# The last product and low parts of a feed-forward chunk placed among the additions of the down projection

## What was changed

The product and the low part become functions of the chunk and the pair. The last product and the last two low parts of chunk cx+1 no longer end `hidden`; they are issued inside `add` of chunk cx, ahead of its additions 2, 6 and 10. The first chunk of a layer, which has no additions beside it, keeps them at the end, and the last `add` of a layer has none to carry. No instruction is added or removed.

```diff
+                def product(cx, v):
+                    dve.wait_ge(pair_read, 6 * cx + v + 1)
+                    dve.wait_ge(sil_ready, 6 * cx + v + 1)
+                    dve.tensor_tensor(tmpb[:, v % 3, :], tmpb[:, v % 3, :], tmpa[:, v % 3, :],
+                                      ALU.mult).then_inc(h32_ready, 1)
+
+                def hidden_low(cx, par, v):
+                    f, tt = v // 3, v % 3
+                    dve.wait_ge(hh_ready, 6 * cx + v + 1)
+                    dve.tensor_tensor(hl[:, par, f, tt * TW:(tt + 1) * TW], tmpb[:, v % 3, :],
+                                      hh[:, par, f, tt * TW:(tt + 1) * TW].bitcast(F32),
+                                      ALU.subtract).then_inc(hl_ready, 1)
...
                     for v in range(6):
                         if 6 * cx + v >= 3:
                             dve.wait_ge(hl_ready, 6 * cx + v - 2)
                         scale(v)
                         if v >= 1:
-                            product(v - 1)
+                            product(cx, v - 1)
                         if v >= 2:
-                            low(v - 2)
-                    product(5)
-                    low(4)
-                    low(5)
-
-                def add(cx, b):
+                            hidden_low(cx, par, v - 2)
+
+                def add(cx, b, rest=None):
+
                     for u in range(24):
                         mo, tt = u // 3, u % 3
+                        if rest is not None and u == 2:
+                            product(rest, 5)
+                        if rest is not None and u in (6, 10):
+                            hidden_low(rest, (rest - c0) % 2, 4 + (u - 6) // 4)
                         if u % 12 == 11:
...
                 hidden(c0, b0, 0)
+                product(c0, 5)
+                hidden_low(c0, 0, 4)
+                hidden_low(c0, 0, 5)
                 for i in range(0, FCH // 2):
                     for j in range(2):
                         hidden(c0 + 1 + 2 * i + j, b0 + 4 + 12 * i + 6 * j, (j + 1) % 2)
-                        add(c0 + 2 * i + j, b0 + 4 + 12 * i + 6 * j + 4)
+                        add(c0 + 2 * i + j, b0 + 4 + 12 * i + 6 * j + 4, c0 + 1 + 2 * i + j)
                 add(c0 + FCH - 1, b0 + B_FFN - 2)
```

More of the change, by code:

```diff
@@ L1008, in scale @@
                                           ALU.mult).then_inc(pair_read, 1)
[L1010 to L1021, removed]
                     for v in range(6):
```

## The program it belongs to

```python
D_FF = ((8 * D_MODEL + 3 * 256 - 1) // (3 * 256)) * 256      # 2816
...
def _swiglu(x, w_in, w_out):
    gate, up = jnp.split(x @ w_in, 2, axis=-1)
    return (jax.nn.silu(gate) * up) @ w_out
...
        h = h + y
        h = h + _swiglu(_rmsnorm(h, w['norm_ffn_g'][li]), w['ffn_w_in'][li], w['ffn_w_out'][li])
```

## The kernel as it stood

| | before |
|---|---|
| time, median of 3 runs (lowest to highest) | 2952.69 us (2950.7 to 2953.35) |
| profiled execution: its time / its span | 2951.0 us / 2949.2 us |
| TensorE busy, matmuls | 2759.7 us, 94% |
| VectorE busy | 1543.8 us, 52% |
| ScalarE busy | 600.8 us, 20% |
| GpSimd busy | 945.5 us, 32% |
| mean granted TensorE clock | 0.974 |
| chain that ended last | TensorE 81%, VectorE 11% |

### Its profile

How to read it: one execution, slowest core, us unless ns; L and a number is a source line. 1 busy time by engine, 2 the same in 40 slices (tenths; PEclk the granted TensorE clock), 3 DMA queues, 4 the chain that set the end, 5 groups by cost and what they waited for, 6 DMA issues and landing times.

```text
span 2949.2 us, 40946 instructions
## 1 busy us (share of the span) xinstructions
PE 2759.7 (94%) x17240; PEld 2695.2 (91%) x17240; DVE 1543.8 (52%) x2332; ACT 600.8 (20%) x1266; POOL 945.5 (32%) x439
## 2 busy tenths in 40 slices
PE   7899989999999999998999989799999999999996
PEld 6798889999999999998999977699999999999996
DVE  7856474444444444667664056446444444444565
ACT  3434331000000000134122155322000000000032
POOL 3322053333333333333433310023333333333430
PEclk9898999999999999999999999899999999999998
DMA  3101111111111111113122221311111111111111
GB/s 132 40 22 59 45 58 37 43 44 43 44 42 45 43 40 48 49 45 111 46 68 88 90 76 52 137 37 50 44 43 44 43 43 44 43 44 43 46 42 59
DMA packets 57831, 160.10 MB, mean 54 GB/s; under 512 B 7341, under 2 KB 28333, under 8 KB 56369
## 3 DMA queue, kind: packets, MB, share of 16 engines
q1 hardware_dynamic: 31056, 109.79, 12.0%
q10 hardware_dynamic: 26592, 47.70, 4.5%
HBM read 137.07 MB, written 20.40 MB: 53 GB/s over the span
## 4 chain that ended last, share of the span: by engine, by line
PE 81%; DVE 11%; issue 4%; ACT 3%; POOL 0%; ACTq 0%; DMA 0%; DVEq 0%; POOLq 0%
PE ps L413 25%; PE ps L415 25%; PE ps L414 25%; DVE hl L1019 3%; DVE tmpb L1013 2%; PE ps L816 1%; PE ps L586 1%; PE ps L853 1%; PE ps L616 1%; DVE xl L904 1%; DVE uc L1175 1%; DVE hb L1480 1%; PE ps L598 0%; DVE cs L1454 0%; DVE rstd L897 0%
## 5 line engine op out<-in xcount | busy, mean ns | idle before, releaser
L413 PE MATMUL ps<-xh,wh 128*128 128x352 f32 x3432 | 1123.1, 327 | 35.7 <-DVE xl L904 21.9
L414 PE MATMUL ps<-xl,wh 128*128 128x352 f32 x3432 | 1115.0, 325 | 0.0
L415 PE MATMUL ps<-xh,wl 128*128 128x352 f32 x3432 | 1114.8, 325 | 0.0
L461 POOL TENSOR_TENSOR wh<-raw,seeds 128x1024 fp32r<-128x1024 f32 x208 | 419.5, 2017 | 1918.8 <-PE ps L415 1912.3
L413 PEld LDWEIGHTS ps<-xh,wh 128*128 128x128 f32 x3432 | 652.3, 190 | 41.2 <-issue 27.7
L414 PEld LDWEIGHTS ps<-xl,wh 128*128 128x128 f32 x3432 | 652.0, 190 | 2.1 <-issue 0.4
L415 PEld LDWEIGHTS ps<-xh,wl 128*128 128x128 f32 x3432 | 652.0, 190 | 0.0
L463 POOL TENSOR_TENSOR wl<-raw,wh 128x1024 fp32r<-128x1024 f32 x208 | 528.1, 2539 | 16.3
L1006 DVE TENSOR_TENSOR tmpa<-ps,rstd 128x352 f32<-128x352 f32 x132 | 69.1, 524 | 717.4 <-PE ps L415 717.4
L413 PE MATMUL ps<-hh,wh 128*128 128x352 f32 x1056 | 351.4, 333 | 60.6 <-DVE x L1044 60.6
L414 PE MATMUL ps<-hl,wh 128*128 128x352 f32 x1056 | 348.8, 330 | 0.0
(11 more groups left out here) (263 smaller groups left out, 2513.5 us busy)
## 6 DMA issues: line engine op xcount, KB each, us to landing
raw<-wstream SPq DMA_DIRECT2D x208, 512.0 KB, 3.6
vod<-stage ACTq DMA_DIRECT2D x72, 128.0 KB, 1.9
vb<-vod ACTq DMA_DIRECT2D x9, 512.0 KB, 4.0
ob<-vod ACTq DMA_DIRECT2D x9, 512.0 KB, 3.7
x<-xT ACTq DMA_DIRECT2D x3, 1408.0 KB, 12.6
x<-xT ACTq DMA_DIRECT2D x2, 2112.0 KB, 8.3
xsave<-x ACTq DMA_DIRECT2D x1, 4224.0 KB, 11.5
x<-xsave ACTq DMA_DIRECT2D x1, 4224.0 KB, 14.4
```

The costliest lines, as they stand in the source:

```text
L413: pe.matmul(out, whi, mhi, start=first, stop=False)
L414: pe.matmul(out, whi, mlo, start=False, stop=False)
L415: return pe.matmul(out, wlo, mhi, start=False, stop=last)
L461: pool.tensor_tensor(hi, raw[:, r, :], zero, ALU.add).then_inc(hi_made, 1)
```

## Forecast, written ahead of the run

TensorE was taken to set the pace in the feed-forward chunks, with one recurring wait for VectorE's first addition. 2952.7 less 60 us of wait and 15 us of clock falls gave 2877 us, range 2866 to 2896.

## Measured

Faster: a run takes 3.0% less time than it did.

The changed kernel takes 2863.12 us (median of 4 runs, 2862.74 to 2864.11) against 2952.52 us before on the same chip: a ratio of 0.9699 with a 95% interval of 0.9682 to 0.9715, 89.4 us less. The profiled execution took 2862.87 us with a span of 2861.1 us.

A forecast was written before the change was run, and what follows sets the result against it.

The forecast's parts named there:

- The main cause: Down projection, unit 8: TensorE's wait for the first addition, 3.03 us in each of 20 chunks, should go entirely.
- the idle time as the profile gives it: TensorE's wait ahead of unit 8 of the down projection, 60.6 us in all, counted as -60 us.
- starting again: TensorE's matmuls around each stop in the feed-forward chunks: the sum held no cost for this beyond the wait.
- The other term: Clock falls after TensorE's gaps: about 1.7 us each, in half the chunks about 17 us, of which 15 were counted.
- The forecast of VectorE's order: Feed-forward turn: first addition done near 2098.1, 2 us ahead of unit 8; addition 2 near 2101.2, unit 10 near 2102.1.
- The rival feared: Down projection: GpSimd delays work between additions, the 3 us wait moves to a later unit; about 2969 us, slower 0.02.

## Looking back

### Why the direction was right and the size was not

The main cause is the one that was forecast: the first addition now comes before TensorE asks for its bank, so TensorE no longer stands for 3.03 us in each of 20 chunks. Its idle time ahead of the down projection's matmuls went from 60.6 us to 0.0, and the two feed-forward stages from 797.0 and 792.0 us to 753.4 and 748.1 us, which is nearly all of the 89.4 us by which the kernel became faster (2952.52 to 2863.12 us).

That the order of the additions brings the gain, and not only that VectorE's operations stretch less (take less of extra time while GpSimd is busy), is shown by the kernel that keeps the change but puts the product and both low parts together ahead of addition 2. Its low parts took 211.9 us, as before the change (210.8), yet it kept 57 us of the gain. What it lost was a wait of 1.16 us a chunk at the unit whose bank addition 2 frees. With the product alone put back ahead of addition 0 the kernel took 2870.83 us: the low parts carry most of the gain.

The stretching still has its part in why the old order was late. At one chunk's turn before the change a low part, the last product and the last two low parts took 2.72, 2.21 and 3.11 us, 8.0 us together, where four unstretched ones at 0.52 us make 2.1. By an estimate from these rows, which leaves out waits for ScalarE, the first addition would have ended 5.9 us earlier without the stretch, and it was late by 3.03. No run here takes GpSimd's work away.

Two terms of the sum failed. The prediction subtracted the idle time as the profile gives it, 60 us, and put starting again at nothing, without a reason. Across a stop the starts of the matmuls lose 3.29 us, 0.26 more than the idle time: the last matmul ahead of the stop runs out its 0.32 us with no other started behind it at 0.16, and the first one behind it is followed after 0.26 us. That is 5.2 us over 20 chunks. The chunk periods agree: 72.86 us with a stop and no fall of the clock, 69.56 us after the change. With the product put back ahead of addition 0 this cost stood almost alone: no idle time ahead of these matmuls, and the two stages still 4.1 us longer.

The other term is the clock. The prediction guessed from two chunks that half of them lose 1.7 us, which makes 17, and counted 15 of it without a reason. The mechanism was right, the size was off. Behind 13 of the 20 stops the granted clock read 0.72 over 6 us, and a chunk with a fall is 1.56 us longer: 20.3 us. There was luck in the guess too: the stretch read for the stop without a fall (2173 to 2179) ends 1.3 us behind that stop, and some falls began 1.4 us behind theirs; over 6 us the clock there read 1.00 all the same. That the falls come from standing is shown by the kernel of before with its old order in which TensorE repeats one unit during the stop: the clock was 1.00 in the two feed-forward stages, they were 20 us shorter, and the kernel took 2936.34 us, 16 us less with 360 matmuls more. The Trainium skill, in TensorE: Matmul & The Clock Gate, section "Loop structure matters more than you think", says that whether matmuls stay warm is set by the loop nest. The trace agrees in part: TensorE's own loops are the same before and after the change, and the falls went from 13 to none with the order of VectorE's instructions.

The sum with the measured terms is 60.6 + 5.2 + 20.3 = 86.1 us, where the prediction had 75. The stages gave 87.5 us; the 1.4 us between the two stay open. The last 2 us up to the 89.4 us of the timed runs lie outside the stages or in the scatter of the runs. The low end of the range left room for 87 us: the two mis-sized terms used up nearly all of it, and the unexplained 3 us carried the time past it.

The forecast of VectorE's order held where it mattered. The first addition was to end 5.5 us after the up projection and did so after 5.4. The product was given 2.2 us and took 1.34, the two low parts 3.1 us and took 1.5. They started when less of a split by GpSimd was left to run (0.96 us of one for the product, 0.60 for the first low part), which made the margin larger than forecast. The rival feared, a wait that only moves to a later unit, did not arise in this placing, but does when the product and both low parts stand together (1.16 us a chunk).

### What to carry to other kernels

When an in-order engine both produces for a later stage and frees buffers for the running one, set a deadline on each operation (here: addition u must end before unit u + 8 starts) and put the work with the late deadline between those with early ones. Price a stop of TensorE by the distance of its matmuls' starts, not by the idle column alone, and count the falls of the clock behind every such stop before the sum is made. A kernel that repeats harmless matmuls in the gap tells the price of the clock from the price of the wait.

### What was not expected of the hardware

Extra matmuls made a kernel faster: 18 repeated matmuls 0.16 us apart in each of 20 stops took 20 us off the two stages, as the clock no longer fell. A stop of 3.03 us brought the clock from 2.4 to 1.2 GHz in 13 of 20 cases, with 0.4 to 1.4 us of full-speed matmuls first (1.4 us from 2103.26 to 2104.64), and a stop of 1.16 us in none of 20. Why seven stops of the same length brought no fall, the runs do not show.

The same operation on VectorE costs more or less by the moment at which it starts: the low part took 0.51 to 2.73 us. Read beside GpSimd's instructions, a stretched one ends just after one of them ends: in the kernel after, the product that starts at 2052.76 ends at 2054.10, and GpSimd's split (2.17 us from 2051.55) ends at 2053.72. The Trainium skill, in the GPSIMD Engine Reference, section "1. Specifications", names contention with VectorE's instructions that have two SBUF inputs; the trace agrees, as the additions, with one input in PSUM, stay at 0.51 to 0.53 us.
